# Stick-breaking attention: suffix sums of the softplus over key tiles, added on GpSimd before TensorE multiplies with ones

### What is the reference?

```python
def _stick_breaking_attention(q, k, v):
    ...
        z = jnp.einsum('bthd,bshd->bhts', q[:, start:end], k[:, :end], preferred_element_type=jnp.float32) * scale
        ...
        past = s_pos < t_pos
        log_1m = jnp.where(past, jax.nn.log_sigmoid(-z), 0.0)
        later = lax.cumsum(log_1m, axis=3, reverse=True) - log_1m
        w = jnp.where(past, jnp.exp(jax.nn.log_sigmoid(z) + later), 0.0)
        outs.append(jnp.einsum('bhts,bshd->bthd', w.astype(v.dtype), v[:, :end]))
```

### What does the change do?

GpSimd adds the later tiles' softplus before TensorE reads it. For tile 1 the sum of tiles 2 and 3, and for tile 0 the sums of tiles 1 to 3, are made in `plus`, split into high and low parts (`tail_1`, `tail_0`) and multiplied with ones once, in place of one product for each later tile. Later tiles that begin a suffix with nothing to add are still read from `sp_hi` and `sp_lo`. The tails lie in free columns of the weight ring. ScalarE may overwrite a softplus only when GpSimd has taken it. GpSimd splits the two slots of `sb_out` that it used to split ahead of the stage after the third and the fifth pair, and the other six behind the stage.

```diff
@@ sb_later (TensorE)
-                for part, made in ((sp_hi, "sp_high"), (sp_lo, "sp_ready")):
+                def behind(e, col, moving, tri=False):
+                    n = moving.shape[-1]
+                    return nc.tensor.matmul(ps[:, bank + e, col:col + n], neg_tri_r[:, :] if tri else neg_ones_r[:, :], moving,
+                                            start=False, stop=True, skip_group_check=True)
+
+                for part, tails, made, tails_made in ((sp_hi, (tail_0[0], tail_1[0]), "sp_high", "tail_high"),
+                                                      (sp_lo, (tail_0[1], tail_1[1]), "sp_ready", "tail_low")):
                     for e in range(2):
                         pe.wait_ge(sem[made], 2 * s + e + 1)
-                        for t in SB_TILES[x]:
-                            for t2 in range(t, TT):
-                                x2 = (2, 1, 0, 0)[t2]
-                                col = SB_AT[t] + (t2 - t) * P
-                                mm = nc.tensor.matmul(ps[:, bank + e, col:col + T - t2 * P],
-                                                      neg_tri_r[:, :] if t2 == t else neg_ones_r[:, :],
-                                                      part[softplus_of(p, x2)][:, e, SB_AT[t2]:SB_AT[t2] + T - t2 * P],
-                                                      start=False, stop=True, skip_group_check=True)
+                        own = part[softplus_of(p, x)]
+                        if x == 0:
+                            behind(e, 0, own[:, e, 0:2 * P], True)
+                            behind(e, P, own[:, e, 2 * P:3 * P])
+                            mm = behind(e, 2 * P, own[:, e, 2 * P:3 * P], True)
+                        else:
+                            t = 2 - x
+                            behind(e, 0, own[:, e, 0:T - t * P], True)
+                            behind(e, P, part[softplus_of(p, x - 1)][:, e, 0:P])
+                            if e == 0:
+                                pe.wait_ge(sem[tails_made], 2 * p + x)
+                            mm = behind(e, 2 * P, tails[t][:, e, :])
@@ sb_logs (ScalarE)
+                if s >= 2 and (s - 2) % 3 < 2:
+                    act.wait_ge(sem["plus_taken"], 2 * ((s - 2) // 3) + (s - 2) % 3 + 1)
@@ sb_softplus (VectorE)
-                    V.scalar_tensor_tensor(l, ps[:, SB_BANK[x]:SB_BANK[x] + 2, 0:cols], 0.0, l, ALU.max, ALU.add)
+                    V.scalar_tensor_tensor(l, ps[:, SB_BANK[x]:SB_BANK[x] + 2, 0:cols], 0.0, l, ALU.max, ALU.add)\
+                        .then_inc(sem["plus_ready"], 1)
                     dve.drain()
+                if s == 3:
+                    dve.wait_ge(sem["plus_taken"], 2)
@@ GpSimd
+            def sb_tails(p):
+
+                l = lg_of(3 * p)
+                pool.wait_ge(sem["plus_ready"], 2 * p + 1)
+                G.tensor_copy(plus[:, :, 0:P], l[:, :, 0:P])
+                G.tensor_tensor(plus[:, :, P:2 * P], l[:, :, P:2 * P], l[:, :, 2 * P:3 * P], ALU.add)\
+                    .then_inc(sem["plus_taken"], 1)
+                pool.drain()
+                if p > 0:
+                    pool.wait_ge(sem["later_done"], 3 * p - 1)
+                G.tensor_copy(tail_1[0][:, :, :], plus[:, :, P:2 * P]).then_inc(sem["tail_high"], 1)
+                pool.drain()
+                G.tensor_tensor(tail_1[1][:, :, :], plus[:, :, P:2 * P], tail_1[0][:, :, :].bitcast(F32), ALU.subtract)\
+                    .then_inc(sem["tail_low"], 1)
+                pool.drain()
+
+                l = lg_of(3 * p + 1)
+                pool.wait_ge(sem["plus_ready"], 2 * p + 2)
+                G.tensor_tensor(plus[:, :, :], plus[:, :, :], l[:, :, P:3 * P], ALU.add).then_inc(sem["plus_taken"], 1)
+                pool.drain()
+                if p > 0:
+                    pool.wait_ge(sem["later_done"], 3 * p)
+                G.tensor_copy(tail_0[0][:, :, :], plus[:, :, :]).then_inc(sem["tail_high"], 1)
+                pool.drain()
+                G.tensor_tensor(tail_0[1][:, :, :], plus[:, :, :], tail_0[0][:, :, :].bitcast(F32), ALU.subtract)\
+                    .then_inc(sem["tail_low"], 1)
+                pool.drain()
+
+            for p in range(SB_PAIRS):
+                sb_tails(p)
+                if p in (2, 4):
+                    split_slot(pool, "sb_out", 0, p // 4)
+            for n in range(2, 2 * RING):
+                split_slot(pool, "sb_out", n // RING, n % RING)
```

More of the change, by code:

```diff
@@ L84 @@
 gate_scaled silu_done hidden_wide hidden_high hidden_ready
-sb_copies sb_values z_done log_done sp_high sp_ready sums_ready later_done w_done pv_done sb_stored
+plus_ready plus_taken tail_high tail_low sb_copies sb_values z_done log_done sp_high sp_ready sums_ready later_done w_done pv_done sb_stored
 c_moved xb_ready k_squares k_sums k_roots k_roped k_turned k_low k_high cmp_done cmp_silu cmp_turned cmp_copied cmp_out
@@ L516, in build @@
         assert r.at <= FREE + DT * T
+        plus = ring[:, 0, 8 * P:SLOT].rearrange("p (e n) -> p e n", e=2)
+        tail_0, tail_1 = ([], [])
+        for n, tail in ((1, tail_0), (2, tail_0)):
+            tail.append(tiled(f"tail_0_{n}", 2, 2 * P, place["ring"] + n * SLOT + 8 * P, F32R))
+        for n in range(2):
+            tail_1.append(tiled(f"tail_1_{n}", 2, P, place["ring"] + 3 * SLOT + 8 * P + 2 * n * P, F32R))
         def lg_of(s):
@@ L2423, in _ @@
             split_first(pool, "ffn1_in_0_0")
-            split_pool(pool, *(name for name, _, _ in ffn_stream("ffn1", 0)[1:]), "sb_qk", "sb_v", "sb_late",
-                       "sb_out", *(name for name, _, _ in ffn_stream("ffn2", 0)), "kv_c", "kv_kv")
+            split_pool(pool, *(name for name, _, _ in ffn_stream("ffn1", 0)[1:]), "sb_qk", "sb_v", "sb_late")
+            def sb_tails(p):
[29 more added lines that the diff above has]
+                split_slot(pool, "sb_out", n // RING, n % RING)
+            split_pool(pool, *(name for name, _, _ in ffn_stream("ffn2", 0)), "kv_c", "kv_kv")
             for n in range(7):
```

### Where does the old version spend its time?

How to read it: one execution, slowest core, us unless ns; L and a number is a source line. 1 busy time by engine, 2 the same in 40 slices (tenths; PEclk the granted TensorE clock), 3 DMA queues, 4 the chain that set the end, 5 groups by cost and what they waited for, 6 DMA issues and landing times.

```text
span 2737.1 us, 36086 instructions
## 1 busy us (share of the span) xinstructions
PE 2702.6 (99%) x13190; PEld 2169.5 (79%) x13190; DVE 1324.9 (48%) x1613; ACT 710.4 (26%) x1243; POOL 1632.3 (60%) x949
## 2 busy tenths in 40 slices
PE   9999999999999999999999999999999999999999
PEld 6777778877888888867888888788888776888887
DVE  7888824474532461176440433642244777543242
ACT  4433413343200110184210113410012476211010
POOL 4566755524665666603666666666566789566565
PEclk9999999999999999999999999999999999999999
DMA  4322222202332322201232332333232100233232
GB/s 180 101 92 91 94 93 85 83 26 70 93 116 78 102 96 93 92 9 43 96 107 85 100 100 88 128 100 111 82 98 94 55 2 2 85 100 115 77 97 87
DMA packets 62028, 235.58 MB, mean 86 GB/s; under 512 B 6880, under 2 KB 7008, under 8 KB 61792
## 3 DMA queue, kind: packets, MB, share of 16 engines
q1 hardware_dynamic: 61920, 234.14, 26.6%
HBM read 232.02 MB, written 2.10 MB: 86 GB/s over the span
## 4 chain that ended last, share of the span: by engine, by line
PE 81%; DVE 5%; POOL 4%; PEld 3%; issue 2%; ACT 1%; DVEq 1%; DMA 1%; PEldq 0%; POOLq 0%; ACTq 0%; SPq 0%
PE ps L364 23%; PE ps L365 23%; PE ps L366 23%; POOL arena L2467 4%; PE ps L1045 2%; PE ps L388 1%; PE ps L382 1%; PE ps L383 1%; PE ps L1029 1%; PEld ps L712 1%; PEld ps L713 1%; PEld ps L714 1%; PE ps L1061 1%; DMA ring<-in_even_in 0%; DVE w_tails L1832 0%
## 5 line engine op out<-in xcount | busy, mean ns | idle before, releaser
L334 POOL TENSOR_TENSOR w_lo<-ring,w_hi 128x1024 fp32r<-128x1024 f32 (+2 forms) x382 | 992.3, 2598 | 56.5 <-issue 3.1
L332 POOL CAST w_hi<-ring 128x1024 fp32r<-128x1024 f32 (+2 forms) x382 | 435.9, 1141 | 906.2 <-PE ps L366 720.7
L364 PE MATMUL ps<-hi,w_hi 128*128 128x512 f32 x2064 | 809.9, 392 | 6.1 <-POOL w_lo L334 3.2
L366 PE MATMUL ps<-hi,w_lo 128*128 128x512 f32 x2064 | 804.0, 390 | 0.0
L365 PE MATMUL ps<-lo,w_hi 128*128 128x512 f32 x2064 | 803.8, 389 | 0.0
L364 PEld LDWEIGHTS ps<-hi,w_hi 128*128 128x128 f32 x2064 | 387.8, 188 | 93.6 <-POOL w_lo L334 6.0
L365 PEld LDWEIGHTS ps<-lo,w_hi 128*128 128x128 f32 x2064 | 387.9, 188 | 82.1 <-issue 2.4
L366 PEld LDWEIGHTS ps<-hi,w_lo 128*128 128x128 f32 x2064 | 387.7, 188 | 81.0
L364 PE MATMUL ps<-hid_hi,w_hi 128*128 128x512 f32 x704 | 274.4, 390 | 0.0
L365 PE MATMUL ps<-hid_lo,w_hi 128*128 128x512 f32 x704 | 274.0, 389 | 0.0
L366 PE MATMUL ps<-hid_hi,w_lo 128*128 128x512 f32 x704 | 273.9, 389 | 0.0
(11 more groups left out here) (369 smaller groups left out, 3326.8 us busy)
## 6 DMA issues: line engine op xcount, KB each, us to landing
ring<-in_ffn_in SPq DMA_DIRECT2D x176, 512.0 KB, 3.5
ring<-in_even_in SPq DMA_DIRECT2D x48, 512.0 KB, 4.6
ring<-in_ffn_out SPq DMA_DIRECT2D x32, 768.0 KB, 4.2
ring<-in_ffn_out SPq DMA_DIRECT2D x32, 640.0 KB, 3.8
ring<-in_even_out SPq DMA_DIRECT2D x16, 512.0 KB, 3.5
ring<-in_sb_qk SPq DMA_DIRECT2D x12, 512.0 KB, 3.5
ring<-in_odd_v SPq DMA_DIRECT2D x8, 512.0 KB, 3.5
ring<-in_odd_r SPq DMA_DIRECT2D x8, 512.0 KB, 3.5
```

The lines of the kernel that those rows point to most:

```text
L332: nc.gpsimd.tensor_copy(high[:, j % 2, 0:cols], ring[:, j, 0:cols])
L334: nc.gpsimd.tensor_tensor(low[:, j % 2, 0:cols], ring[:, j, 0:cols], high[:, j % 2, 0:cols].bitcast(F32), ALU.subtract).then_inc(sem["w_re ...
L364: nc.tensor.matmul(bank, w_hi[:, j % 2, w], x_hi[:, k, :], start=(k == 0), stop=False)
L366: mm = nc.tensor.matmul(bank, w_lo[:, j % 2, w], x_hi[:, k, :], start=False, stop=(k == kt - 1))
```

### How fast was the old version?

| | |
|---|---|
| median of 3 runs | 2734.67 us (2733.76 to 2736.94) |
| profiled execution: own time, span | 2738.84 us, 2737.1 us |
| TensorE (PE) busy | 2702.6 us, 99% |
| VectorE (DVE) busy | 1324.9 us, 48% |
| ScalarE (ACT) busy | 710.4 us, 26% |
| GpSimd (POOL) busy | 1632.3 us, 60% |
| stick-breaking stage, 1180 to 1190 us: PE, DVE, ACT, POOL busy | 9.98, 7.86, 8.17, 0.00 us |
| granted TensorE clock there | 1.00 |

### What happened to the run time?

New time over old: 1.0062, so slower.

The changed kernel takes 2753.14 us in the median of 6 runs (2752.21 to 2755.80), the kernel before 2734.46 us (6 runs): a ratio of 1.0062, 95% interval 1.0052 to 1.0073. It is slower by 18.7 us, against a forecast of 4 to 5 us and a range that ended at 2751. The profiled execution took 2752.21 us, its span 2750.3 us.

The account below looks back on a forecast made before the run. The prediction took TensorE to bind the stick-breaking stage, with VectorE just behind. Against 2734.46 us before, 9 to 14 us lost and 6 or 7 saved gave 2739 us as likeliest, range 2728 to 2751.

Parts of the forecast that it names:

- TensorE binds, and the shortened sums save 6 to 7 us: Stick-breaking stage: TensorE sets the pace, and fewer, narrower suffix-sum matmuls save at most 6 to 7 us in eight pairs.
- price of 0.6 ns a column: First two key tiles' suffix sums on TensorE: 1.22 us difference for 2048 columns, about 0.6 ns each, part of it waiting.
- 0.7 to 0.9: First key tile's suffix sums on TensorE: the 1536 columns saved are worth 0.7 to 0.9 us a pair.
- VectorE's operations in SBUF wait for GpSimd's, 1 to 1.5 us a pair beyond slack: Softplus rounding and splitting: VectorE waits for GpSimd's operations, some 1 to 1.5 us a pair beyond slack, handed to TensorE.
- GpSimd's work for it: Behind each softplus, GpSimd copies, adds, rounds and subtracts 2048 columns a pair, about 4.5 us a pair.
- Two weight splits inside the stage, 1 to 2 us: Two weight splits on GpSimd now lie inside the stick-breaking stage and cost 1 to 2 us more in all.
- 9 to 14 us lost against 6 or 7 saved: Whole stage: VectorE's waits and the weight splits together lose 9 to 14 us; shorter TensorE sums save 6 or 7.

### Why was the prediction wrong?

The main cause: GpSimd's sums hold up VectorE, and VectorE is part of the ring of waits that paces the stage. With GpSimd's half of the change alone, its sums read by no other engine, a pair of heads took 14.18 us in place of 12.54, the rounding of 384 columns from SBUF to SBUF 828 to 830 ns in place of 357, the subtraction about 1040 in place of 555. That kernel took 2753.44 us beside 2736.13 (ratio 1.0063); some 6 us of it are not the sums but two weight splits that met the last pair, and the lower clock there. Over the whole stage the sums cost about 11 us of the 18 that the changed kernel lost.

- *TensorE binds, and the shortened sums save 6 to 7 us.* This step failed: they saved nothing. With the fewer and narrower matmuls alone, and GpSimd idle, the kernel took 2736.57 us beside 2736.13 (ratio 1.0002), and the time from one pair to the next stayed what it was to within 0.02 us. What paces a pair is a ring over three engines: sums of the first step and scores on TensorE, three activations on ScalarE, then VectorE's softplus, split and store, on which the next pair's first sums wait. The sums that were shortened, of the second and third step, are not in that ring. The rows before already held it. The chain of waits left TensorE for just these operations in three of the eight pairs, here for 5.6 us, and TensorE's weight loads waited 12.6 us for VectorE's rounding (last row; busy us, mean ns, idle before):

```profile
1199.94 1.02 ACT arena L1543
...
1201.03 1.06 ACT arena L1545
...
1202.16 0.64 ACT arena L1568
...
1202.89 0.69 DVE arena L2110
...
1205.13 0.44 DVE sp_hi L2112
```

```profile
L1045 PEld LDWEIGHTS ps<-sp_hi,neg_tri_r 128*128 128x128 f32 x64 | 11.4, 188 | 15.2 <-DVE sp_hi L2112 12.6 <-issue 2.4
```

Elsewhere the chain stayed on TensorE, which was busy 9.98 of 10 us with modelled ends. The Trainium skill, "Trainium Kernel Development and Optimization", section "Performance Expectations", says that matmul busy time misleads because matmuls are pipelined, and that the busy share of weight loads tells more. The trace bears it out: weight loads were busy 6.5 of 10 us in this stage. The prediction's price of 0.6 ns a column was too high as well. Where TensorE did not wait, three products with ones took 0.35 us from start to next start, and the two that remain 0.27; four such groups a pair give about 0.3 us, where it had 0.7 to 0.9.
- *VectorE's operations in SBUF wait for GpSimd's, 1 to 1.5 us a pair beyond slack.* Right in mechanism and nearly in size: 1.64 us a pair and about 11 us over the stage, inside the 8 to 12 that the step implies. (With the clock kept up by extra matmuls the stage took 14.0 us more than before, and 3.0 of them are the splits below.) GpSimd's work for it was larger than the prediction had it: 2560 columns by the diff and 5.9 us a pair by the trace, not 2048 and 4.5. VectorE's operations that read PSUM were not touched (0.69 us in the middle of a weight subtraction of 2.37 us). The Trainium skill, "SBUF — State Buffer", section "Who interferes with whom", says that VectorE and GpSimd share one pair of ports, that copies in a two-port mode hold it for a whole instruction, that operations with two SBUF inputs need its read side against GpSimd's reads, and that those with at most one SBUF input outside such a mode do not contend. The trace agrees for the subtractions, which have two SBUF inputs, and for the operations that read PSUM; the rounding is held up as a copy in such a mode would be, but no run here shows its mode.
- *Two weight splits inside the stage, 1 to 2 us.* Mis-sized: 1.50 us each, 3.0 us in all. Moved behind the last pair they met that pair's split of the softplus instead, and the kernel took 2755.31 us.
- Not foreseen, and so put at nothing: the clock. Where TensorE waited for VectorE the granted clock fell to 0.50 in stretches of 3 to 7 us, and four matmuls of scores, which are in the ring, then took 2.03 in place of 1.08 us. Pairs with a lowered clock were longer by 0.5 to 1.1 us, 3.7 us in sum in the profiled execution and 1.0 us in a second one. With extra matmuls that do nothing useful the clock stayed up and the kernel took 2749.74 us beside 2754.33, though the intervals of the two ratios still overlap.

The six times from one pair to the next grew by 17.0 us in the profiled execution: 9.9 us for the sums and 3.0 for the splits, read where the clock stayed up, and 3.9 by which they exceed those of the kernel with extra matmuls (the 3.7 above, and some 0.3 us of a pair behind a lowered clock). The prediction had 9 to 14 us lost against 6 or 7 saved. The sums and splits lost 14, the clock about 4 in this execution, and the saving was nil.

What stays open: whether shorter operations on GpSimd, or sums placed beside VectorE's PSUM operations, would have left the ring alone. That was not tried, and since the matmuls saved are worth nothing here, no gain over the kernel before is to be expected of it.

### What carries over to other kernels?

Before counting time saved on an engine that a chain of waits names everywhere, look for a ring over several engines beside it: see whether the busy engine's weight loads already wait for another engine, then take the saved work out alone and see whether the period of one iteration changes at all. An idle GpSimd is not free for elementwise work while VectorE works from SBUF to SBUF: a VectorE operation that met one of GpSimd's here was held until about its end, and 5.9 us of GpSimd's work lengthened a pair by 1.64 us. Waits put into a dense stream of matmuls can cost twice, since they may also lower TensorE's clock for the work behind them.

### What was not expected of the hardware?

- The clock fell without one long gap. Ahead of the fall at about 1184 us TensorE was busy 1.57 and 1.37 of 2 us, with single waits of 0.2 to 0.5 us; other stretches just as thin (1.50 and 1.20 us from 1212 us; 1.06 us at 1220, with a single wait of 0.94 us) were followed by none. The falls differed between two executions of the same kernel. The Trainium skill, "TensorE: Matmul & The Clock Gate", section "What's actually happening", says that the clock has two levels, set by how busy the engine has lately been; the two levels agree with the 0.50 and 1.00 seen here.
- The hold works both ways: beside VectorE's two subtractions of 512 columns in the last pair, with the weight splits moved there, GpSimd's rounding of 1024 columns took 1.24 and its subtraction 2.61 us. Just ahead of them the same two took 1.04 and 2.36 us.
- 384 matmul columns of 1280, and four of sixteen matmuls, were taken from the third step of an engine that the rows show busy 9.7 to almost 10 of 10 us, and the period of the loop stayed at 12.54 us.
